# A scan tile's state and own outputs one round later, in one TensorE block with the next tile's transposes

**Trace summary.** How to read it: one execution, slowest core, us unless ns; L and a number is a source line. 1 busy time by engine, 2 the same in 40 slices (tenths; PEclk the granted TensorE clock), 3 DMA queues, 4 the chain that set the end, 5 groups by cost and what they waited for, 6 DMA issues and landing times.

```text
span 263.6 us, 4408 instructions; the slowest of 8 cores (262.6 to 263.8 us)
## 1 busy us (share of the span) xinstructions
PE 253.3 (96%) x1701; PEld 237.4 (90%) x1701; DVE 220.9 (84%) x448; ACT 136.7 (52%) x200; POOL 18.5 (7%) x28
## 2 busy tenths in 40 slices
PE   7999999999999999999999999999999999999991
PEld 7868689999999999999999999999998998888880
DVE  3588993998899976898598899979998759999983
ACT  3679742772697540301213344153394476688942
POOL 3003000000000000000000000000420000012603
PEclk9999999999999999999999999999999999999998
DMA  6999524304610460155067038029117408999822
GB/s 172 296 324 334 195 81 120 121 0 159 175 67 0 162 209 33 48 193 160 0 173 223 9 109 260 28 89 267 44 38 238 124 5 220 297 293 331 286 88 80
DMA packets 11508, 39.87 MB, mean 151 GB/s; under 512 B 1248, under 2 KB 2016, under 8 KB 11488
## 3 DMA queue, kind: packets, MB, share of 16 engines
q1 hardware_dynamic: 11488, 39.60, 48.1%
HBM read 39.07 MB, written 0.52 MB: 150 GB/s over the span
## 4 chain that ended last, share of the span: by engine, by line
PE 53%; DVE 31%; ACT 5%; issue 4%; DMA 4%; SPq 2%; DVEq 0%; ACTq 0%
DVE w_lo L1069 9%; PE ps L687 9%; PE ps L689 9%; PE ps L688 9%; PE ps L740 8%; DVE y_c L1364 6%; DMA x_in<-x_chunk 4%; DVE xs L1128 4%; PE ps L910 3%; PE ps L896 2%; PE ps L754 2%; PE ps L755 2%; PE ps L756 2%; DVE h_lo L1077 2%; DVE xr L1113 2%
## 5 line engine op out<-in xcount | busy, mean ns | idle before, releaser
L687 PE MATMUL ps<-h_hi,w_hi 128*128 128x346 f32 (+3 forms) x224 | 75.1, 335 | 0.0
L689 PE MATMUL ps<-h_hi,w_lo 128*128 128x346 f32 (+3 forms) x224 | 72.8, 325 | 0.0
L688 PE MATMUL ps<-h_lo,w_hi 128*128 128x346 f32 (+3 forms) x224 | 72.7, 325 | 0.0
L1069 DVE TENSOR_TENSOR w_lo<-w_raw,w_hi 128x1024 fp32r<-128x1024 f32 x42 | 51.0, 1235 | 4.5 <-ACT w_hi L431 4.4
L687 PEld LDWEIGHTS ps<-h_hi,w_hi 128*128 128x128 f32 x224 | 42.2, 188 | 1.7 <-DVE h_lo L1077 1.3
L688 PEld LDWEIGHTS ps<-h_lo,w_hi 128*128 128x128 f32 x224 | 42.2, 188 | 0.3
L689 PEld LDWEIGHTS ps<-h_hi,w_lo 128*128 128x128 f32 x224 | 42.1, 188 | 0.4
L431 ACT ACTIVATE w_hi<-w_raw 128x1024 fp32r<-128x1024 f32 x42 | 41.9, 1045 | 0.2 <-DMA w_raw<-w_tiles 0.2
L505 ACT ACTIVATE xs<-xr,prm 128x694 f32<-128x694 f32 (+1 forms) x16 | 13.1, 820 | 52.6 <-DVE xr L1113 52.6
L740 PE MATMUL ps<-h_own,w_raw 128*128 128x130 f32 (+2 forms) x288 | 37.4, 285 | 0.0
L740 PEld LDWEIGHTS ps<-h_own,w_raw 128*128 128x128 f32 x288 | 35.8, 190 | 0.0
(11 more groups left out here) (188 smaller groups left out, 362.3 us busy)
## 6 DMA issues: line engine op xcount, KB each, us to landing
w_raw<-w_tiles SPq DMA_DIRECT2D x62, 512.0 KB, 5.0
x_in<-x_chunk SPq DMA_DIRECT2D x2, 940.0 KB, 14.5
x_in<-x_chunk SPq DMA_DIRECT2D x2, 684.0 KB, 9.9
more_raw<-w_tiles SPq DMA_DIRECT2D x2, 512.0 KB, 8.2
x_in<-x_chunk SPq DMA_DIRECT2D x4, 228.0 KB, 7.7
pg<-post_g SPq DMA_DIRECT2D x1, 512.0 KB, 8.9
x_tm<-x_own SPq DMA_DIRECT2D x1, 512.0 KB, 10.0
out<-ob SPq DMA_DIRECT2D x2, 256.0 KB, 2.3
```

The costliest lines, as they stand in the source:

```text
L687: mm(dst, hi, h_hi[:, k, a:a + w], start=(k == 0), stop=False)
L688: mm(dst, hi, h_lo[:, k, a:a + w], start=False, stop=False)
L689: last = mm(dst, lo, h_hi[:, k, a:a + w], start=False, stop=(k == KD - 1))
L1069: eng.tensor_tensor(halves("lo", s), halves("raw", s), halves("hi", s).bitcast(F32), ALU.subtract).then_inc(wlo_dve, 1)
```

**Old kernel.**

| what | before |
| --- | --- |
| time, median of 3 runs | 266.19 us (265.62 to 266.78) |
| profiled execution: time / span of the slowest core | 265.79 us / 263.8 us |
| granted TensorE clock, mean by core | 0.994 to 0.999 |
| TensorE (PE) busy | 253.3 us, 96% |
| VectorE (DVE) busy | 220.9 us, 84% |
| ScalarE (ACT) busy | 136.7 us, 52% |
| TensorE's waits, all listed | 1.7 + 1.6 + 0.5 + 0.5 + 0.3 us |
| chain that ended last | PE 53%, DVE 31%, ACT 5%, issue 4%, DMA 4% |
| busy tenths of DVE in 40 slices | 3588993998899976898598899979998759999983 |

**Computes.**

```python
def hybrid_mixer(h, w_in, w_out, ...):
    proj = jnp.einsum('bld,dn->bln', h, w_in)
    (a_b, a_c, a_x, a_z, b_z, b_x, b_bm, b_cm, b_dt, c_a, c_g, c_z) = jnp.split(proj, IN_SPLITS, axis=-1)
    y_a = a_b * causal_dwconv(a_c * a_x, conv_a_w) * silu(a_z)
    xbc = silu(causal_dwconv(concatenate([b_x, b_bm, b_cm]), ssm_conv_w, ssm_conv_b))
    xs, bs, cs = jnp.split(xbc, ...)
    y_b = ssd_scan(xs, bs, cs, b_dt, dt_bias, a_log, d_skip)
    y_b = rmsnorm(y_b * silu(b_z), ssm_norm_g)
    u = layernorm(causal_dwconv(c_a * sigmoid(c_g), conf_conv_w, conf_conv_b), conf_ln_g, conf_ln_b)
    y_c = silu(u) * silu(c_z)
    return jnp.einsum('blm,md->bld', concatenate([y_a, y_b, y_c]), w_out)
```

**Change tried.** In round n the state of tile n-2 is summed, then the nine transposes of tile n-1 are made, then the own outputs of tile n-2, all in one block behind the first chunk. The second group of four transposes goes to the state's bank, once the state has been copied out, and the ninth to the outputs' bank. The statistics of branch C get their own quarter of bank 7.

```diff
+    y_own, y_state, conf_stat = (ps[:, bY, P * i:P * (i + 1)] for i in range(3))
+    def turned_at(r, rows, i=0, n=1):
+        a = P * i if r < 2 else HALF - P
+        return ps[0:rows, (bT, bS, bY)[r], a:a + P * n]
...
# ScalarE, round n
                 silu(1 + n, xs[(n - 1) % 2])
             if n == 7:
                 quad("cz", ACT.Silu)
+            if n > 1:
+                state_copy(n - 2)
             split_until(x + 2)
...
             first_tap(2 + n, 1, xr[n % 2], xs[n % 2])
-            state_copy(n - 1)
...
# ScalarE, after the rounds (n = 7)
         quad("z0", ACT.Silu)
+        state_copy(n - 1)
         split_until(OUT0 + 2)
         quad("z1", ACT.Silu)
         head_b(0, 4)
-        split_until(OUT0 + 5)
         state_copy(n)
...
# TensorE
-        def turn(n, r):
-            if r == 0:
-                eng.wait_ge(silu_done, 3 + n)
-            if n == 0 and r == 0:
+        def turn(n):
+            eng.wait_ge(silu_done, 3 + n)
+            if n:
+                eng.wait_ge(expanded, 3 * n)
+            else:
                 eng.wait_ge(cb_ready, 1)
-            if (n, r) != (0, 0):
-                eng.wait_ge(expanded, 3 * n + r)
-            for i in range(4 if r < 2 else 1):
-                a, w = TOK_TILES[4 * r + i]
-                last = eng.transpose(ps[0:w, bT, P * i:P * (i + 1)], xs[n % 2][:, a:a + w], ident[:])
-            last.then_inc(turned, 1)
-
-        def add_state(n, half):
-            eng.wait_ge(expanded, 3 * n + half + 1)
...
+                eng.wait_ge(ea_exp, 4)
+            for r in range(3):
+                if r == 1 and n:
+                    eng.wait_ge(state_copied, n)
+                if r == 2 and n > 1:
+                    eng.wait_ge(y_read, n - 1)
+                if r == 2 and n == N_B - 2:
+                    eng.wait_ge(csd_done, 1)
+                for i in range(4 if r < 2 else 1):
+                    a, w = TOK_TILES[4 * r + i]
+                    last = eng.transpose(turned_at(r, w, i), xs[n % 2][:, a:a + w], ident[:])
+                last.then_inc(turned, 1)
+
+        def add_state(n):
+            eng.wait_ge(expanded, 3 * n + 2)
...
-            for m in range(4 * half, 4 * half + 4):
+            for m in range(NPT):
                 last = mm(ps[:, bS, 0:P], b_tok[...], xdd[0:PT, m, :], start=(m == 0), stop=(m == NPT - 1))
-            if half:
-                last.then_inc(state_done, 1)
+            last.then_inc(state_done, 1)
...
# TensorE, round n
             long_chunk(x, 0)
             if n == 1:
                 broadcast_cum(2)
-            turn(n - 1, 0)
+            else:
+                add_state(n - 2)
+                turn(n - 1)
+                if n == 6:
+                    c_mean()
+                own_y(n - 2)
...
             long_chunk(x, 1)
-            turn(n - 1, 1)
-            if n == N_B - 2:
-                c_mean()
...
-            if n > 1:
-                add_state(n - 1, 0)
-            else:
+            if n == 1:
                 broadcast_cum(3)
             long_chunk(x, 2)
-            turn(n - 1, 2)
-            if n == 1:
-                add_state(n - 1, 0)
-            add_state(n - 1, 1)
             for i, t in enumerate(GROUP[n]):
...
-                if i == (1 if t[0] in HALO else 3):
+                if n == 1 and i == 1:
+                    turn(0)
...
+                if n == N_B - 1 and i == 5:
+                    add_state(n - 1)
+                    eng.wait_ge(*short_free_after("z0"))
+                    turn_gate("z0_t", g_tok[1])
+                    turn(n)
                     own_y(n - 1)
-                if n == N_B - 1:
-                    if i == 5:
-                        eng.wait_ge(*short_free_after("z0"))
-                        turn_gate("z0_t", g_tok[1])
-                        turn(n, 0)
-                    if i == 7:
-                        turn(n, 1)
...
         out_tile(0)
-        add_state(n, 0)
+        add_state(n)
         out_tile(1)
-        turn(n, 2)
-        add_state(n, 1)
         out_tile(2)
         eng.wait_ge(*short_free_after("z1"))
         turn_gate("z1_t", g_tok[0])
+        own_y(n)
         out_tile(3)
-        own_y(n)
...
# VectorE, round n
             evac_long(("x", n), 0)
...
-            expand(n - 1, 0)
...
             conf_some(6)
+            if n > 4:
+                split_until(x + 2)
+            if n > 1:
+                expand(n - 1, 0)
+                expand(n - 1, 1)
+                finish_y(n - 2)
+                expand(n - 1, 2)
...
             split_until(x + 2)
             evac_long(("x", n), 1)
-            expand(n - 1, 1)
...
             evac_long(("x", n), 2)
-            expand(n - 1, 2)
...
-                if i == (1 if t[0] in HALO else 3):
-                    finish_y(n - 1)
+                if n == 1 and i == 1:
+                    for r in range(3):
+                        expand(0, r)
...
# VectorE, after the rounds
-        split_until(OUT0 + 3)
+        split_until(OUT0 + 1)
+        finish_y(n - 1)
         expand(n, 2)
```

More of the change, by code:

```diff
@@ L627, in _ @@
                 eng.wait_ge(cvar_done, 1)
-                act(rstd[:], ps[:, bY, 0:P], ACT.Sqrt, bias=prm_col("ln_eps")).then_inc(csd_done, 1)
+                act(rstd[:], conf_stat, ACT.Sqrt, bias=prm_col("ln_eps")).then_inc(csd_done, 1)
             first_tap(2 + n, 1, xr[n % 2], xs[n % 2])
-            state_copy(n - 1)
             if n == 7:
@@ L883, in c_by_b @@
             last.then_inc(cb_done, 1)
-        def turn(n, r):
-            if r == 0:
-                eng.wait_ge(silu_done, 3 + n)
-            if n == 0 and r == 0:
-                eng.wait_ge(cb_ready, 1)
-            if (n, r) != (0, 0):
-                eng.wait_ge(expanded, 3 * n + r)
-            for i in range(4 if r < 2 else 1):
-                a, w = TOK_TILES[4 * r + i]
-                last = eng.transpose(ps[0:w, bT, P * i:P * (i + 1)], xs[n % 2][:, a:a + w], ident[:])
-            last.then_inc(turned, 1)
-        def add_state(n, half):
-            eng.wait_ge(expanded, 3 * n + half + 1)
-            if half == 0:
-                if n:
-                    eng.wait_ge(state_copied, n)
-                else:
-                    eng.wait_ge(ea_exp, 3)
-                    eng.wait_ge(b_copied, 4)
-            for m in range(4 * half, 4 * half + 4):
+        def turn(n):
[3 more added lines that the diff above has]
+            else:
+                eng.wait_ge(cb_ready, 1)
+                eng.wait_ge(ea_exp, 4)
+            for r in range(3):
+                if r == 1 and n:
+                    eng.wait_ge(state_copied, n)
+                if r == 2 and n > 1:
[8 more added lines that the diff above has]
+            eng.wait_ge(expanded, 3 * n + 2)
+            if n:
+                eng.wait_ge(state_copied, n)
+            else:
+                eng.wait_ge(b_copied, 4)
+            for m in range(NPT):
                 last = mm(ps[:, bS, 0:P], b_tok[0:PT, n // 4, m, :], xdd[0:PT, m, :], start=(m == 0), stop=(m == NPT - 1))
-            if half:
-                last.then_inc(state_done, 1)
+            last.then_inc(state_done, 1)
         def own_y(n):
@@ L920, in own_y @@
                 eng.wait_ge(y_read, n)
[L921 to L926, removed]
             for h in range(2):
-                mm(ps[:, bY, 0:P], xd[n % 2][:, h, :], e_all[:, 2 * n + h, :], start=(h == 0), stop=(h == 1))
-            mm(ps[:, bY, P:2 * P], state[:], c_own[:, n // 4, :], start=True, stop=True).then_inc(y_done, 1)
+                mm(y_own, xd[n % 2][:, h, :], e_all[:, 2 * n + h, :], start=(h == 0), stop=(h == 1))
+            mm(y_state, state[:], c_own[:, n // 4, :], start=True, stop=True).then_inc(y_done, 1)
         def c_mean():
             eng.wait_ge(csum_done, 2)
-            eng.wait_ge(y_read, N_B - 3)
-            mm(ps[:, bY, 0:P], ones_c[:], csum[:, 0, :], start=True, stop=True).then_inc(cmean_done, 1)
+            mm(conf_stat, ones_c[:], csum[:, 0, :], start=True, stop=True).then_inc(cmean_done, 1)
         def c_var():
             eng.wait_ge(csqs_done, 2)
-            mm(ps[:, bY, 0:P], ones_c[:], csq[:, 0, :], start=True, stop=True).then_inc(cvar_done, 1)
+            eng.wait_ge(expanded, 3 * (N_B - 2))
+            mm(conf_stat, ones_c[:], csq[:, 0, :], start=True, stop=True).then_inc(cvar_done, 1)
         long_chunk(("x", 0), 0)
@@ L961, in _ @@
                 broadcast_cum(2)
-            turn(n - 1, 0)
+            else:
+                add_state(n - 2)
[3 more added lines that the diff above has]
+                own_y(n - 2)
+            if n == 6:
+                eng.wait_ge(ga_ready, 1)
+                turn_gate("ga_t", g_tok[0])
             if n == N_B - 1:
@@ L966, in _ @@
             long_chunk(x, 1)
-            turn(n - 1, 1)
-            if n == N_B - 2:
-                c_mean()
-            if n == 6:
-                eng.wait_ge(ga_ready, 1)
-                turn_gate("ga_t", g_tok[0])
-            if n > 1:
```

(39 more changed lines are left out.)

**Predicted.** TensorE, busy 96% of the span, was taken as the bound: 266.2 - 0.3 (fewer switches) + 1.0 (waits for the state copy) = 266.9 us, between 265.0 and 269.3 us.

**After the run.** Run time went up by 5.8%.

| what | before | after |
| --- | --- | --- |
| time, median | 266.04 us in six runs beside it | 281.0 us in six runs |
| ratio, 95% interval | | 1.0579 (1.0548 to 1.0609) |
| profiled execution: span of the slowest core | 263.8 us | 279.2 us (core 1) |
| granted TensorE clock, mean by core | 0.994 to 0.999 | 0.988 to 0.999 |
| PE / DVE / ACT busy | 253.3 / 220.9 / 136.7 us | 257.1 / 220.8 / 137.1 us |

What follows compares the result with a forecast made beforehand.

Steps and rivals of the forecast that it cites:

- Merging the blocks: TensorE, one block a round instead of four: some twenty fewer float32r switches, each under 0.02 us, save 0.0 to 0.4 us.
- The wait for ScalarE's copy of the state: TensorE's transposes into the state's bank wait 0.6 us, 0.44 us covered: about 0.15 us in seven rounds, +1.0 us.
- each of two semaphore hops: Between TensorE and ScalarE around the state copy: estimated at 0.1 us each, within the 0.6 us round trip.
- Nothing is removed: TensorE: the same nine transposes, eight state products and three output products per scan tile; only float32r switching can gain.
- that round trip: TensorE's last state product to ScalarE's 0.26 us copy and back to the transposes: 0.6 us, +1.0 us in all uncovered.
- TensorE's 96% busy and its few waits: The bound where the change acts: TensorE busy 96% of the span, all waits about 4.6 us.
- The clearly slower way: ScalarE's copy ahead of weight splits makes w_hi about 1 us late; four rounds cost 4 us, 270.5 us; slower: chance 0.33.
- VectorE's slack: VectorE runs some 3 us ahead of the units; thought to absorb most of the late w_hi.
- the state sum was entered with 0.9 us: TensorE's state sum, in timing the weight splits on ScalarE: 165.19 + 0.9 + 0.4 = 166.5.

**Why the prediction was wrong.**

The change made the kernel 5.8% slower, 281.0 us, where 266.9 us and a range up to 269.3 us had been forecast. The main cause is the place on TensorE's queue to which the state products, the eight products that sum a scan tile's state, were moved: from around the third chunk of their own round to ahead of the second chunk of the next. With them alone put back behind the third chunk the kernel took 274.9 us, and the ratio to the kernel before fell from 1.058 to 1.030. The second is the product of the mean of branch C, which was pulled one chunk forward with the block: with this alone put back the ratio was 1.041, and with both put back 1.013. This one product moved forward in the kernel before, with nothing else, cost 2.1% (5.7 us).

- Merging the blocks would save only 0.0 to 0.4 us, as a switch of operand type costs next to nothing. Right: the merged block of 31 records took 3.50 us, 0.113 us a record, and a block of four before the change took 0.11 each.
- The wait for ScalarE's copy of the state would cost about 0.15 us a round. Right in size: 0.14 us where it was read, 1.0 us in six rounds. The 0.1 us that this sum used for each of two semaphore hops was an estimate that no row of before showed. After the change the copy starts 0.03 us behind the end of the last state product (124.43 to 124.46) and the next weight load 0.05 us behind the copy (124.74 to 124.79).
- "Nothing is removed", and what is added is that round trip: this is the step that failed. From TensorE's 96% busy and its few waits it was taken that TensorE alone counts, and that moving a product within its queue is free. The trace of before holds the numbers against it for rounds 2 and 3, the two with short tiles. After the third chunk VectorE needs 4.9 us until the slot of the third short tile is free; TensorE came there after 5.2 us, and 1.6 us of that was the scan's small work. With this work moved ahead of the second chunk TensorE came after 3.6 us and waited 1.1 us, in each of the two rounds, which lost 1.47 us each. With the state products put back the wait went, and the second of these rounds took 22.02 us, as before; the two stalls of 1.74 us told next went with it, and their rounds took 20.53 and 20.44 us (20.47 and 20.44 before).
- The clearly slower way was named as ScalarE's copy standing ahead of the weight splits, with 270.5 us (its own 266.9 + 4 us is 270.9), and it was thought that VectorE's slack would take up most of it. This mechanism took a large part in rounds 4 and 5, the first two with units, and the slack did not cover it. TensorE stood 1.74 us ahead of the next scan tile, twice, for w_lo, the half of the split weight that VectorE makes. With the copy alone put behind the splits both stalls went and 3.0 of the 4.2 us that these rounds had lost came back, but the kernel still took 279.4 us, a ratio of 1.047 against 1.058, and the rounds with short tiles were not touched. Two sizes were off: the state sum was entered with 0.9 us, and its sixteen records take 1.78 us (122.48 to 124.26). And of the slack of some 3 us only the 1.57 us by which w_lo was ready early could be used; VectorE's wait for w_hi in the middle of the round did not shrink but grew from 1.39 to 1.99 us.
- VectorE's own order, with the four steps of the scan ahead of its evacuation of the second chunk, was not looked at. It has a part in that last wait. With the evacuation put first the rounds with units took 20.67 and 20.60 us (22.56 and 22.59 with the change, 20.47 and 20.44 before it) and both 1.74 us stalls went. In the rounds with short tiles this order is worse: the waits for their slot grew from 2.2 to 6.5 us, and the kernel took 285.8 us. So the 1.74 us stalls end a chain through the state products, the copy, w_hi and VectorE's order, and each of three single edits removed them: the products put back, the copy put behind the splits, and the evacuation put first. So no one member alone is shown to be their cause.
- The mean of branch C was not looked at. Before the change its sum was ready at 190.2 us and its product started at 190.63 us, 8.9 us behind the start of its round, so it had 0.4 us to spare. The change had TensorE come to it 7.0 us behind the start of the round (194.22 us), and the product started 8.8 us behind it, with the sum. This stalled TensorE for 1.8 us on every core, and on four of the eight the granted clock was then 0.50 for 3.4 us, 1.7 us more. Every granted clock in the profiled executions before and after is 1.00 or 0.50, that is 2.4 or 1.2 GHz. This agrees with the Trainium skill, page "TensorE: Matmul & The Clock Gate", section "What's actually happening", whose table has these two states.

Open: with both moves undone the kernel is still 1.3% (3.6 us) slower than before. The trace has it in round 6 (1.6 us) and behind the start of round 7 (1.8 us). In round 6 TensorE waits 0.48 us for the silu of a scan tile and 0.75 us for VectorE to read bank 7 before the product of the mean, and the second of these comes from a wait that the changed kernel did not have. Behind round 7 it waits 0.8 us for the gate's copy and 0.8 us for w_lo (0.5 before). No run took these apart, nor put back the state products together with VectorE's evacuation order in the rounds with units alone.

**What to carry to other kernels.**

An engine that is never idle may be so because its order of work just covers another engine's lag. Before small products are gathered into one block, measure for each place that they leave how long the next shared slot or operand needs after the last big product (here 4.9 us) and how long the queue is busy until it asks for it (5.2 us): if the difference is less than what is moved away, the move costs the rest in each round. Do the same for each one-off product that rides along, as an in-order queue waits in full for a late sum (here 4 us for a product moved 4.4 us forward). An order that suits one kind of round can cost in another: VectorE's evacuation put first cost 4.8 and 1.3 us in the rounds with short tiles and gave 1.9 and 2.0 us in those with units.

**What the runs showed of the hardware.**

- The stall of 1.83 us ahead of the mean was met by 3.4 us at the granted clock 0.50 on four cores and by none on the other four, at the same stall. The stalls of 1.74 us ahead of scan tiles 5 and 6 were followed by no fall on any core. A stall of 2.16 us at the mean (with the copy put behind the splits) was met by the lower clock on seven of eight cores. Stalls of 3.8 us (with the state products put back) and 4.0 us (the mean alone moved) were met by it on all eight, for 3.4 us on some and 6.8 us on others.
- The lower clock set in between 2.2 us before the end of such a stall and 1.3 us after it; where it lasted 6.8 us it had set in 0.7 to 2.2 us before the end.
- So a stall can cost more than its length: 1.83 us idle and 1.7 us more at the lower clock; 4.0 us idle, and the round 6.7 us longer (28.38 us against 21.65).
- Float32 records of 128 columns go by at 0.11 us each between float32r products, and a record costs the same in a block of 4 as in one of 31.
